# The expert rows are scaled by the gate row on their way out of PSUM, and their addition moves into the second block's program, beside the first pass of its feed-forward on half of the tokens

## The chip, the cores and the metric

The kernel runs on one core of one Trainium2 chip, in one launch. The metric is the device time of that core in microseconds. Before the change it is 2746.08 us, the median of three runs (2744.77 to 2746.16). The core has five instruction engines: TensorE (PE, with its weight loads as PEld), VectorE (DVE), ScalarE (ACT), GpSimd (POOL) and SyncE (SP), and sixteen DMA engines that all of them feed. Each engine runs its own stream of instructions in order and meets the others through semaphores.

## What is computed

Two transformer blocks follow each other on 512 tokens of 1024 features. The change sits at their seam: the last step of the first block is a mixture of experts, the first step of the second is a feed-forward layer. Cut to that:

```python
def _hier_moe(h, rg_w, rg_b, re_w, re_b, w1, w3, w2):
    ...                       # two of sixteen experts per token, gate = weight of each
    out = jnp.zeros_like(t)
    for e in range(N_EXPERTS):
        hid = jax.nn.silu(t @ w1[e]) * (t @ w3[e])
        out = out + gate[:, e:e + 1] * (hid @ w2[e])
    return out.reshape(shp)

def first_block(...):
    ...
        x = x + g_f[:, None] * _hier_moe(hf, ...)
    return x

def second_block(x, ...):
    for l in range(DEPTH_2):
        h = 0.5 * _swiglu(x, ffn_w_gate[l, 0], ffn_w_up[l, 0], ffn_w_down[l, 0])
        x = _layernorm_2(ALPHA * x + h, ln_g[l, 0], ln_b[l, 0])
        ...                   # mixer, layer norm, second feed-forward, layer norm
```

The row `g_f` (in the kernel `gf_row`) is one row of 1024 numbers that holds for every token, so it may be multiplied in before or after the two expert rows of a token are weighted and summed.

## The kernel before

Tokens lie on the 128 partitions, in four token blocks of 128 (`xtok[:, b, :]`). All products are taken in three passes of fp32r matmuls: each operand is split into a high part (made by ScalarE as a rounded copy, `..._hi`) and a low part (made by VectorE as the difference, `..._lo`). So every weight tile of 128x1024 fp32 (512 KB) costs one ScalarE instruction, then one VectorE instruction, and then TensorE may use it.

The expert stage. The tokens are sorted into blocks of 128 slots, each block of one expert; here there are 17 such blocks. A loop (`turn(j)` on ScalarE and VectorE, `Fori` on TensorE and SyncE) runs over them. Per block TensorE multiplies the rows by 8 tiles of `w1` and `w3` and, one block behind, the hidden rows by 4 tiles of `w2`, with six split tiles in flight. The result of a block stands in two PSUM banks (`PS[:, 6:8]`). In `store` ScalarE copies it to `y_buf` and stores it to a scratch tensor in HBM (`ys`, named `expert_rows` in the trace). Semaphore `e_y` tells TensorE that the PSUM banks are free, `e_st` that the store has landed, `e_all` that all have.

The addition. A program block of its own follows. GpSimd gathers from `ys`, by the slot numbers of each token, the first and the second expert row of each token block (8 indirect DMAs of 512 KB); per token block ScalarE scales the first by its gate, VectorE adds the second times its gate, multiplies by `gf_row`, and adds to `xtok`. TensorE and SyncE have no part in it. Then the first block's semaphores are cleared, with a barrier of all engines.

The second block. A small program block sets two constants on GpSimd (L1753, L1754), and then `ffn(0)` begins. SyncE loads four weight tiles (512 KB each, in runs of 512 bytes, `load_tile`, L1554); TensorE transposes the first 256 tokens (`transposes`, L1730), ScalarE and VectorE split the result (`turn_act` L1739, `turn_dve` L1745) into `xT_hi` and `xT_lo`; then TensorE does the units. A unit is a gate tile and an up tile against the tokens: unit 0 and unit 1 are the first two hidden tiles against the first 256 tokens (48 matmuls of 128x256 each), then come the transposes of the other 256 tokens, then units 2 and further. Each program block (`with nc.Block()`) begins when all engines have left the one before. Within a block every engine's order is the order in which its code is written; no scheduler changes it.

The lines that are spoken of below: `store` and its activation (L1367), `hidden` and `hidden_lo` (L1440, L1444), the split of an expert tile (L1004), the gathers (L1487), the four steps of the addition (L1504, L1494, L1496, L1498), the split of a tile in the second block (L1560 on ScalarE, L1564 on VectorE) and its products (L1568 to L1570).

## Time and profile before

| | us |
|---|---|
| median of three runs | 2746.08 |
| the profiled execution's own time | 2744.36 |
| its span | 2742.3 |
| TensorE busy | 2530.3 (92%) |
| VectorE busy | 1362.9 (50%) |
| ScalarE busy | 1014.2 (37%) |
| GpSimd busy | 93.5 (3%) |
| mean granted TensorE clock | 0.968 of full speed |

The times in the rows are microseconds from the start of the span. A timeline row gives start, length, engine, line, operation, output and inputs, shape and count, and in brackets how long the engine had been idle before it and what ended that. The length of an instruction is a little more than the distance to the next one when two follow without a wait, since their ends overlap. A row of stretches gives the busy time of each engine in the stretch, the granted clock of TensorE (1.00 is the upper of its two levels, 2.4 GHz, and 0.50 the lower, 1.2 GHz), the mean share of the DMA engines in use, and GB/s. A queue row gives packets, MB and share of the sixteen engines; q1 is what SyncE issues, q0 what GpSimd issues, q10 what ScalarE issues.

### The profile page before, as it was taken

Reading aid. Unit: us, or ns where it says so; the run is one execution under the profiler, and the core shown is the slowest. Engines: PE = TensorE matmul, PEld = TensorE weight load, DVE = VectorE, ACT = ScalarE, POOL = GpSimd, SP = SyncE. Lnnn points to the kernel's source line nnn. Section 1 sums busy time; section 2 is a strip of 40 time slices with the busy share of each in tenths; the row PEclk is TensorE's granted clock in tenths of the full one; section 3 lists DMA queues with packets and bytes.
Section 4 is the critical chain, followed back from the end, with each engine's and each line's share of the span. In section 5 each row is a group of like instructions: output and inputs, shape, how many; then the busy total and the mean of one; then the engine's idle time right before and its main releaser. Section 6 shows DMA issues by size and latency. Waiting matters only on the chain. (4 is left out here: it accounts for less than half of the span.)

```text
span 2742.3 us, 33585 instructions
## 1 busy us (share of the span) xinstructions
PE 2530.3 (92%) x12358; PEld 2076.9 (76%) x12358; DVE 1362.9 (50%) x2019; ACT 1014.2 (37%) x1469; POOL 93.5 (3%) x113
## 2 busy tenths in 40 slices
PE   8897794999959999999799999999999987999998
PEld 2576773788849888886688888798888866888886
DVE  0445655799954333367763332443323777623324
ACT  1325443788833222223632322233222345322221
POOL 0051001000010000000000000000000000000000
PEclk9999896999979999999999999999999998999999
DMA  9483256999944333331142333233334211323332
GB/s 373 152 239 108 104 230 242 336 398 412 411 184 120 97 99 93 120 89 46 42 116 77 99 95 97 85 108 93 98 94 121 80 62 33 107 84 99 92 96 73
DMA packets 319710, 391.13 MB, mean 143 GB/s; under 512 B 15306, under 2 KB 227946, under 8 KB 319613
## 3 DMA queue, kind: packets, MB, share of 16 engines
q1 hardware_dynamic: 307288, 347.16, 38.3%
q0 software_dynamic: 9024, 33.03, 3.4%
q10 hardware_dynamic: 3300, 9.62, 0.9%
q8 instruction: 64, 1.05, 0.2%
q14 instruction: 34, 0.27, 0.0%
HBM read 355.61 MB, written 41.95 MB: 145 GB/s over the span
## 5 line engine op out<-in xcount | busy, mean ns | idle before, releaser
L1568 PE MATMUL PS<-xT_hi,w_part_hi 128*128 128x512 f32 (+1 forms) x1472 | 556.9, 378 | 20.8 <-PEq L1784 8.3
L1569 PE MATMUL PS<-xT_lo,w_part_hi 128*128 128x512 f32 (+1 forms) x1472 | 555.7, 378 | 0.0
L1570 PE MATMUL PS<-xT_hi,w_part_lo 128*128 128x512 f32 (+1 forms) x1472 | 555.2, 377 | 0.0
L1564 DVE TENSOR_TENSOR w_part_lo<-w_raw,w_part_hi 128x1024 fp32r<-128x1024 f32 x126 | 154.2, 1226 | 369.3 <-ACT w_part_hi L1560 368.9
L1568 PEld LDWEIGHTS PS<-xT_hi,w_part_hi 128*128 128x128 f32 x1472 | 280.3, 190 | 74.6 <-DVE w_part_lo L1564 23.1
L1564 DVE TENSOR_TENSOR w_part_lo<-w_raw_more,w_part_hi 128x1024 fp32r<-128x1024 f32 x126 | 154.2, 1226 | 362.5 <-ACT w_part_hi L1560 362.1
L1570 PEld LDWEIGHTS PS<-xT_hi,w_part_lo 128*128 128x128 f32 x1472 | 280.3, 190 | 50.3
L1569 PEld LDWEIGHTS PS<-xT_lo,w_part_hi 128*128 128x128 f32 x1472 | 280.3, 190 | 49.5
L1560 ACT ACTIVATE w_part_hi<-w_raw 128x1024 fp32r<-128x1024 f32 x126 | 133.3, 1060 | 399.5 <-PE PS L1570 375.7
L1560 ACT ACTIVATE w_part_hi<-w_raw_more 128x1024 fp32r<-128x1024 f32 x126 | 133.3, 1060 | 388.4 <-PE PS L1570 380.8
L1568 PE MATMUL PS<-w_part_hi,h_hi 128*128 128x512 f32 x576 | 228.1, 396 | 0.0
L1569 PE MATMUL PS<-w_part_lo,h_hi 128*128 128x512 f32 x576 | 227.8, 395 | 0.0
L1570 PE MATMUL PS<-w_part_hi,h_lo 128*128 128x512 f32 x576 | 227.8, 395 | 0.0
L1004 DVE TENSOR_TENSOR xT_lo<-expert_w_raw,xT_hi 128x1024 fp32r<-128x1024 f32 x136 | 162.1, 1221 | 38.3 <-ACT xT_hi L1375 37.0
L1375 ACT ACTIVATE xT_hi<-expert_w_raw 128x1024 fp32r<-128x1024 f32 x132 | 138.3, 1059 | 62.8 <-PE PS L171 53.2
L1568 PE MATMUL PS<-xT_hi,h_hi 128*128 128x256 f32 (+1 forms) x512 | 158.8, 310 | 0.5 <-DVE h_lo L1564 0.5
L1570 PE MATMUL PS<-xT_hi,h_lo 128*128 128x256 f32 (+1 forms) x512 | 158.4, 309 | 0.0
L1569 PE MATMUL PS<-xT_lo,h_hi 128*128 128x256 f32 (+1 forms) x512 | 158.4, 309 | 0.0
L1814 ACT ACTIVATE h_hi<-hsum 128x512 f32 (+1 forms) x104 | 58.9, 567 | 202.4 <-DVE hsum L1866 202.4
L1570 PEld LDWEIGHTS PS<-w_part_hi,h_lo 128*128 128x128 f32 x576 | 108.3, 188 | 26.1
L1568 PEld LDWEIGHTS PS<-w_part_hi,h_hi 128*128 128x128 f32 x576 | 108.3, 188 | 26.0
L1569 PEld LDWEIGHTS PS<-w_part_lo,h_hi 128*128 128x128 f32 x576 | 108.3, 188 | 26.0
(475 smaller groups left out, 4215.5 us busy)
## 6 DMA issues: line engine op xcount, KB each, us to landing
expert_w_raw<-in_w SPq DMA_DIRECT2D x170, 512.0 KB, 7.6
wada<-in_w_ada SPq DMA_DIRECT2D x12, 2048.0 KB, 19.9
w_raw<-in_ffn_w_gate SPq DMA_DIRECT2D x44, 512.0 KB, 3.8
w_raw<-in_ffn_w_up SPq DMA_DIRECT2D x44, 512.0 KB, 3.8
w_raw_more<-in_ffn_w_gate SPq DMA_DIRECT2D x44, 512.0 KB, 3.8
w_raw_more<-in_ffn_w_up SPq DMA_DIRECT2D x44, 512.0 KB, 3.9
w_raw<-in_ffn_w_down SPq DMA_DIRECT2D x44, 512.0 KB, 3.8
w_raw_more<-in_ffn_w_down SPq DMA_DIRECT2D x44, 512.0 KB, 3.8
```

The lines of the kernel that those rows point to most:

```text
L1004: nc.vector.tensor_tensor(e_wlo(t.slot), e_raw(t.slot), e_whi(t.slot).bitcast(f32), ALU.subtract).then_inc(e_lo, 1)
L1375: nc.scalar.activation(e_whi(t.slot), e_raw(t.slot), ACT.Copy).then_inc(e_hi, 1)
L1560: nc.scalar.activation(t.hi, raw[t.n % 4], ACT.Copy).then_inc(w_hi, 1)
L1564: nc.vector.tensor_tensor(t.lo, raw[t.n % 4], t.hi.bitcast(f32), ALU.subtract).then_inc(w_lo, 1)
L1568: nc.tensor.matmul(out, a[0][a_at], b[0][b_at], start=first, stop=False, skip_group_check=True)
L1569: nc.tensor.matmul(out, a[0][a_at], b[1][b_at], start=False, stop=False, skip_group_check=True)
L1570: return nc.tensor.matmul(out, a[1][a_at], b[0][b_at], start=False, stop=last, skip_group_check=True)
L1814: nc.scalar.activation(h_hi[:, ds(w.i, 1), w.cols], hsum[:, w.two:w.two + 1, 0:w.width], ACT.Copy).then_inc(f["h_hi_ready"], 1)
```

## The change

There are five edits.

1. In the expert stage VectorE takes the block's result out of PSUM (`rows_out`) and multiplies it by `gf_row` as it does so; ScalarE only issues the store (`send`), three tile splits later than before. `rows_out(j - 1)` stands right behind `hidden_lo(j)`. At the end of the stage `rows_out(before_last)` stands ahead of `hidden_lo(n_blocks)` and of the splits of the last two tiles.
2. The program block of the addition goes, with `y_first` and `y_second`. The gathers write into the buffers of the expert weights (`expert_w_raw`, handed over as `S.y_rows`).
3. The addition stands in a new first program block of the second block's code: per token block two instructions on VectorE, `xtok += gate * row`, straight from the gathered rows.
4. In the same program block SyncE loads the first two tiles of the feed-forward, ScalarE and VectorE split them, and TensorE transposes the first 256 tokens when their two token blocks are added, and computes unit 0. On VectorE the order is: the splits of both tiles, token blocks 0 and 1, the low parts of the transposed tokens, token blocks 2 and 3.
5. The clearing of the semaphores and its barrier (`finish_first`) come after this program block. The program block of the two constants goes; they are set in the one of `ffn(0)`, where ScalarE waits for them. Tiles 2 and 3 are loaded by SyncE in that of `ffn(0)`, since their buffers (`w_raw_more`) are only allocated when the first block's have been freed.

```diff
@@ expert stage, GpSimd
+            pool.wait_ge(e_all, 1)
@@ expert stage, ScalarE
-            def store(n, done):
-                act.wait_ge(e_used, done)
-                act.wait_ge(e_st, 16 * n)
-                nc.scalar.activation(yb[:, :], PS[:, 6:8, :].rearrange("p a n -> p (a n)"), ACT.Copy).then_inc(e_y, 1)
+            def send(n):
                 act.wait_ge(e_y, n + 1)
                 act.dma_start(ys[ds(n * P - P, P), :], yb[:, :]).then_inc(e_st, 16)
...
                 hidden_hi(j)
-                if not first:
-                    store(j - 1, At(j, 11, 1).done)
                 for n in range(7, 10):
                     hi(At(j, n))
+                if not first:
+                    send(j - 1)
                 silu(j + 1, At(j, 3))
...
             hidden_hi(n_blocks)
-            store(before_last, Near(11).done)
-            store(n_blocks, Last(3).done)
+            send(before_last)
+            send(n_blocks)
@@ expert stage, VectorE
+            def rows_out(n, done):
+                dve.wait_ge(e_used, done)
+                dve.wait_ge(e_st, 16 * n)
+                V.tensor_tensor(yb[:, :], PS[:, 6:8, :].rearrange("p a n -> p (a n)"), gf_row[:, :], ALU.mult).then_inc(e_y, 1)
...
                 hidden_lo(j)
+                if not first:
+                    rows_out(j - 1, At(j, 11, 1).done)
                 for n in range(7, 12):
                     lo(At(j, n))
...
             hidden(n_blocks, Near(7))
+            rows_out(before_last, Near(11).done)
+            hidden_lo(n_blocks)
             lo(Last(2))
             lo(Last(3))
-            hidden_lo(n_blocks)
+            rows_out(n_blocks, Last(3).done)
@@ the program block of the addition
-            for b in range(TB):
-                dve.wait_ge(s_first, b + 1)
-                V.scalar_tensor_tensor(yB[:, b, :], yB[:, b, :], gates[:, 1, b:b + 1], yA[:, b, :], ALU.mult, ALU.add)
-                dve.drain()
-                V.tensor_tensor(yB[:, b, :], yB[:, b, :], gf_row[:, :], ALU.mult)
-                dve.drain()
-                V.tensor_tensor(xtok[:, b, :], xtok[:, b, :], yB[:, b, :], ALU.add)
...
@@ second block
+    with nc.Block() as block:
+        @block.sync
+        def _(sp):
+            for k in range(2):
+                load_tile(sp, ffn_tile(0, k), up_src(0, 0, k % 2, k // 2))
+        @block.gpsimd
+        def _(pool):
+            for b in range(TB):
+                for k in range(2):
+                    nc.gpsimd.indirect_dma_start(out=S.y_rows[:, 2 * b + k, :], ...).then_inc(y_in[b], 16)
+        @block.scalar
+        def _(act):
+            for k in range(2):
+                split_hi(ffn_tile(0, k))
+            for kc in range(KC):
+                turn_act(act, 0, 0, kc)
+        @block.vector
+        def _(dve):
+            def added(b):
+                dve.wait_ge(y_in[b], 32)
+                for k in range(2):
+                    last = nc.vector.scalar_tensor_tensor(xtok[:, b, :], S.y_rows[:, 2 * b + k, :], S.gates[:, k, b:b + 1], xtok[:, b, :], ALU.mult, ALU.add)
+                    if k == 0:
+                        dve.drain()
+                last.then_inc(rows_in, 1)
+            for k in range(2):
+                split_lo(ffn_tile(0, k))
+            added(0)
+            added(1)
+            for kc in range(KC):
+                turn_dve(dve, 0, 0, kc)
+            added(2)
+            added(3)
+        @block.tensor
+        def _(pe):
+            transposes(pe, 0, 0)
+            for k in range(2):
+                t = ffn_tile(0, k)
+                pe.wait_ge(w_lo, t.made)
+                for kc in range(KC):
+                    if k == 0:
+                        pe.wait_ge(xT_ready, kc + 1)
+                    last = product(PS[:, k, 0:CUT], (t.hi, t.lo), ...)
+                last.then_inc(w_used, 1)
+    S.finish_first()
@@ ffn(0)
                 def _(sp):
                     if s == 0:
-                        for k in range(4):
+                        for k in range(2, 4):
                             load_tile(sp, T(k), up_src(l, j, k % 2, k // 2))
```

The order of VectorE's instructions at the two places that matter. First the middle of a turn of the expert loop. Before, from the low part of the hidden rows on (`REGISTER_ALU` rows work out a semaphore count):

```order
L1444 TENSOR_TENSOR hidden_T_lo<-PS,hidden_T_hi 128x512 [waits ex_hT_hi]
L1003 REGISTER_ALU
L1004 TENSOR_TENSOR xT_lo<-expert_w_raw,xT_hi 128x1024 [waits ex_hi]
L1003 REGISTER_ALU
L1004 TENSOR_TENSOR w_part_lo<-expert_w_raw,w_part_hi 128x1024 [waits ex_hi]
```

The same place of the changed program:

```order
L1445 TENSOR_TENSOR hidden_T_lo<-PS,hidden_T_hi 128x512 [waits ex_hT_hi]
L1447 REGISTER_ALU
L1448 REGISTER_ALU [waits ex_used]
L1449 TENSOR_TENSOR y_buf<-PS,gf_row 128x1024 [waits ex_store]
L1003 REGISTER_ALU
L1004 TENSOR_TENSOR xT_lo<-expert_w_raw,xT_hi 128x1024 [waits ex_hi]
```

One instruction more stands between the hidden rows and the next tile, and it waits for TensorE's last product of the block before and for the landing of the store before.

Second, VectorE's way over the seam. Before, from the end of the expert stage (`L1264` leaves it; the three addition rows come four times, the first time is shown) to the first tiles of the feed-forward, in two pieces:

```order
L1264 UNCONDITIONAL_BRANCH
L1489 UNCONDITIONAL_BRANCH
L1494 SCALAR_TENSOR_TENSOR y_second<-y_second,gates,y_first 128x1024
L1496 TENSOR_TENSOR y_second<-y_second,gf_row 128x1024
L1498 TENSOR_TENSOR xtok<-xtok,y_second 128x1024
```

```order
L1481 UNCONDITIONAL_BRANCH
L1859 UNCONDITIONAL_BRANCH
L1564 TENSOR_TENSOR w_part_lo<-w_raw,w_part_hi 128x1024 x2
L1745 TENSOR_TENSOR xT_lo<-PS,xT_hi 128x256 x8
L1564 TENSOR_TENSOR h_lo<-w_raw_more,h_hi 128x1024 x2
```

The same way in the changed program, where `expert_w_raw` holds the gathered rows:

```order
L1264 UNCONDITIONAL_BRANCH
L1747 UNCONDITIONAL_BRANCH
L1544 TENSOR_TENSOR w_part_lo<-w_raw,w_part_hi 128x1024 x2
L1752 SCALAR_TENSOR_TENSOR xtok<-expert_w_raw,gates,xtok 128x1024 x4
L1718 TENSOR_TENSOR xT_lo<-PS,xT_hi 128x256 x8
L1752 SCALAR_TENSOR_TENSOR xtok<-expert_w_raw,gates,xtok 128x1024 x4
L1728 UNCONDITIONAL_BRANCH
```

The splits of the two weight tiles now stand ahead of the whole addition, where they stood behind it. SyncE's loads moved with them:

```order
L1264 UNCONDITIONAL_BRANCH
L1729 UNCONDITIONAL_BRANCH
L1534 DMA w_raw<-in_ffn_w_gate 128x8x128
L1534 DMA w_raw<-in_ffn_w_up 128x8x128
L1728 UNCONDITIONAL_BRANCH
L1826 UNCONDITIONAL_BRANCH
L1534 DMA w_raw_more<-in_ffn_w_gate 128x8x128
L1534 DMA w_raw_more<-in_ffn_w_up 128x8x128
```

Two of the four loads are issued at the same time as the gathers, the other two wait for the end of the new program block.

## Rows read from the trace of the kernel before

**Rows 1.** Timeline from the expert stage's end to the second block's start

```profile
782.37 0.49 PE L169 MATMUL PS<-xT_hi,hidden_T_hi 128*128 128x512 f32 x1 [1.79 <-ACT y_buf L1367]
...
788.27 1.02 ACT L1367 ACTIVATE y_buf<-PS 128x1024 f32<-128x1024 f32 x1 [6.14 <-PE PS L171]
...
793.18 0.99 POOL L1487 DMA_INDIRECT y_first<-expert_rows,slot_index  x1 [331.20 <-PEq L1481]
...
800.90 1.28 DVE L1494 SCALAR_TENSOR_TENSOR y_second<-y_second,gates,y_first 128x1024 f32<-128x1024 f32 x1 [18.96 <-ACT y_first L1504]
...
802.27 1.23 DVE L1496 TENSOR_TENSOR y_second<-y_second,gf_row 128x1024 f32<-128x1024 f32 x1
...
814.96 1.23 DVE L1498 TENSOR_TENSOR xtok<-xtok,y_second 128x1024 f32<-128x1024 f32 x1
817.70 0.10 POOL L1753 MEMSET ln_eps<- 128x1 f32 x1 [14.70 <-DVEq L1750]
...
818.23 0.40 SPq L1554 DMA_DIRECT2D w_raw<-in_ffn_w_gate  x1
...
818.27 3.65 PE L1730 MATMUL PS<-identity,xtok 128*128 128x128 f32 x16 [30.13 <-PEq L1750]
```

**Rows 2.** Timeline of the feed-forward's start, units 0 and 1

```profile
822.28 1.06 ACT L1560 ACTIVATE w_part_hi<-w_raw 128x1024 fp32r<-128x1024 f32 x1 [13.05 <-DMA w_raw<-in_ffn_w_gate]
823.37 1.23 DVE L1564 TENSOR_TENSOR w_part_lo<-w_raw,w_part_hi 128x1024 fp32r<-128x1024 f32 x1 [7.19 <-ACT w_part_hi L1560]
...
825.14 1.23 DVE L1564 TENSOR_TENSOR w_part_lo<-w_raw,w_part_hi 128x1024 fp32r<-128x1024 f32 x1 [0.54 <-ACT w_part_hi L1560]
826.28 2.73 DVE L1745 TENSOR_TENSOR xT_lo<-PS,xT_hi 128x256 fp32r<-128x256 f32 x8
...
826.84 0.55 PE L1568 MATMUL PS<-xT_hi,w_part_hi 128*128 128x256 f32 x1 [4.92 <-DVE xT_lo L1745]
...
834.22 0.19 PEld L1568 LDWEIGHTS PS<-xT_hi,h_hi 128*128 128x128 f32 x1
...
840.00 1.91 PE L1730 MATMUL PS<-identity,xtok 128*128 128x128 f32 x16
```

**Rows 3.** Stretches: time, busy per engine, granted clock, DMA share, GB/s

```profile
510.60:765.07 254.47, 252.56 (x1178) 209.31 (x1177) 227.13 (x211) 207.97 (x226) 0.00 (x0) 0.99 1.02 403
...
793.00:793.50 0.50, 0.00 (x0) 0.00 (x0) 0.00 (x0) 0.00 (x0) 0.32 (x1) 0.59 0.00 0
...
818.00:831.00 13.00, 7.80 (x37) 7.46 (x38) 6.96 (x12) 6.47 (x12) 0.00 (x0) 0.51 0.95 242
831.00:900.00 69.00, 69.00 (x489) 64.84 (x488) 23.13 (x38) 20.08 (x37) 0.00 (x0) 1.00 0.34 100
```

**Rows 4.** Timeline of VectorE in one turn of the expert loop

```profile
741.72 1.22 DVE L1434 TENSOR_TENSOR rows_T_lo<-PS,rows_T_hi 128x1024 fp32r<-128x1024 f32 x1
...
749.95 1.23 DVE L1004 TENSOR_TENSOR xT_lo<-expert_w_raw,xT_hi 128x1024 fp32r<-128x1024 f32 x1 [0.73 <-ACT xT_hi L1375]
...
756.48 1.23 DVE L1004 TENSOR_TENSOR xT_lo<-expert_w_raw,xT_hi 128x1024 fp32r<-128x1024 f32 x1 [0.77 <-ACT xT_hi L1375]
```

**Rows 5.** Stretches of 0.4 us: first and last with data of the gathers

```profile
794.80:795.20 0.40, 0.00 (x0) 0.00 (x0) 0.00 (x0) 0.00 (x0) 0.40 (x1) 0.50 0.73 92
...
807.20:807.60 0.40, 0.00 (x0) 0.00 (x0) 0.33 (x2) 0.00 (x0) 0.00 (x0) 0.50 0.21 82
```

**Rows 6.** Queues from 369 to 371 us, weight load beside GpSimd's large store

```profile
q0 software_dynamic: 136, 0.56, 67.8%
q1 hardware_dynamic: 136, 0.28, 35.7%
```

**Rows 7.** Queue of SyncE from 822 to 824 us, weight tiles alone

```profile
q1 hardware_dynamic: 1134, 0.57, 113.7%
```

**Rows 8.** DMA issues from 359 to 405 us: KB each, median us to landing

```profile
w_raw<-in_w_out SPq DMA_DIRECT2D x6, 512.0 KB, 8.9
```

**Rows 9.** DMA issues from 2 to 4 us, while SyncE's large loads begin

```profile
b_adaT<-in_b_adaT ACTq DMA_DIRECT2D x1, 24.0 KB, 7.0
```

81 lines of the change are left out of this document (33 added, 48 removed).

## The prediction

> **What bounds the kernel now.** I read the page first: TensorE is busy for 92% of the span, so a change pays where TensorE stands idle. Then the granted clock and busy times by stretch, and at the seam the timeline, which shows who waits for whom; last the DMA queues there.
>
> In the expert loop TensorE is busy 252.56 of 254.47 us, with VectorE (227.13) and ScalarE (207.97) below it [rows 3]. At the seam it does nothing from its last expert product (ScalarE takes the result at 788.27) to its first transpose at 818.27, and little until its first product at 826.84 [rows 1, 2]. After 831 it is busy 69.00 of 69.00 us at full clock [rows 3]. So whatever moves the end of unit 1 (840.00, where the transposes of the other tokens start [rows 2]) moves the end of the kernel by as much. The seam is a chain: store of the last expert rows, barrier, gathers from 793.18, addition on VectorE from 800.90 to 814.96 + 1.23 = 816.19, clearing and barriers to 818.23, load of a weight tile, its split, unit 0, unit 1.
>
> **The expert loop.** `rows_out` adds one VectorE instruction per turn. The trace has its shape, 128x1024 out of PSUM with a second operand: 1.22 us [rows 4], 1.14 to the next one, as 825.14 to 826.28 between rows of this length [rows 2]. In a turn VectorE is idle 0.73 us right behind the place of the insertion, and 0.77 us later [rows 4]; over the stretch it is idle 254.47 - 227.13 = 27.3 us in some 14 turns, 1.9 a turn. The 1.14 us fit: the next tile is late by some 0.4 us, and the second pause takes that up. TensorE's last product of the block before, which `rows_out` waits for, stands ahead of the transposes of the hidden rows in TensorE's own order, so this wait is over when it is reached. ScalarE loses the 1.02 us copy [rows 1]; it is not the bound, and its `send` stands behind three splits, by which time the row is written. Loop: 0 (bounds: 0 and, if only half of a turn's idle time could be used, 0.2 x 15 = 3 us).
>
> **The stage's end.** Before the last four tiles TensorE waited 1.79 us for ScalarE's copy [rows 1], which stood behind the high part of the hidden rows. VectorE is free earlier, does the scaling first and the low part after it: I work out 0.2 us gained. The last result takes 1.22 instead of 1.02 us and one hop between engines: 0.1 to 0.2 lost. Together 0.
>
> **The new program block.** Before, 23 us lie between 793.18 and 816.19, all without TensorE. Now the addition is 8 instructions on VectorE instead of 12 (and ScalarE's four are gone), and TensorE has unit 0 beside its second half. But VectorE's first two instructions are the splits of the two weight tiles, so no row is added before the second tile has landed. When it lands is the term on which the sign hangs.
>
> The gathers move data from 794.8 to 807.6, 12.8 us, alone on the DMA engines [rows 5]. The loads now run beside them on another queue. What sharing looks like is in the trace: from 369 to 371 us, with a large store on q0 in 4 KB packets and a load on q1 in 2 KB packets, each queue moves 136 packets [rows 6]: the engines take one packet of each in turn, whatever its size. Such a load landed after 8.9 us [rows 8], and one of only 24 KB beside SyncE's large loads after 7.0 [rows 9]; a weight tile beside three others needs 822.28 - 818.23 = 4.05 us [rows 2]. The feed-forward's tiles come in the smallest packets: 1134 packets for 0.57 MB in 2 us [rows 7], 503 bytes each, so a tile is 1040 packets and two are 2080, against 8 x 144 = 1152 of the gathers. One for one, the gathers end while some 700 to 900 packets of the tiles are still to come, and the second tile lands last of all. Its time then follows from the work alone: 2080 packets at 567 per us are 3.7 us of all engines, behind 12.8 us of gathers: 807.6 + 3.7 = 811.3. The head start of SyncE's loads and the pauses in the gathers take some 0.5 us off, the time from last byte to semaphore puts it back. I take 811.3. Bounds: 812.5 (no overlap gained, 0.9 for the semaphore) and 799 (the tiles served first).
>
> The Trainium skill, "DMA: Bandwidth & Descriptors", section "Queues, rings and completion order", says that an engine goes round its queues by whole packets, typically of 9 to 17 descriptors. If a turn of q1 were nine runs of 512 bytes, the two tiles would be through early, and the sum would be that of the first rival. The trace has equal counts of 4 KB and 2 KB pieces [rows 6] and so speaks for turns of one piece; no row has it for pieces of 512 bytes.
>
> From the landing, step by step:
> - ScalarE's split to VectorE's: 823.37 - 822.28 = 1.09; VectorE's to its next: 1.14 [rows 2]. 813.5.
> - Token blocks 0 and 1, four instructions of 1.28 us: 802.27 - 800.90 = 1.37 within a pair (a drain between them [rows 1]), 1.2 to the next pair (not in the trace; between 1.14 and 1.28): 5.2. 818.7.
> - TensorE's 16 transposes: 3.65 [rows 1]. 822.4. Those of unit 0 follow, beside VectorE.
> - VectorE's eight low parts take 2.73, 0.34 each [rows 2]; three are done under the transposes, five and a hop remain: 2.0. 824.4.
> - Token blocks 2 and 3: 5.2. 829.6. Unit 0 took 834.22 - 826.84 = 7.38 us, half of it at the low clock [rows 2, 3]; from 822.4 it ends at 829.8. It is hidden, just: nothing is left of the cover, and if it starts late or stays at the low clock, it takes over.
> - Clearing and barriers: 817.70 - 816.19 = 1.5 to the next program block [rows 1]; that of the constants (817.70 to 818.23) no longer stands between. 831.1. ScalarE's new wait for the constants ends long before its splits.
> - Tiles 2 and 3 are only issued now: 4.05 + 1.09 + 1.23 + a hop = 6.4 to TensorE's first product of unit 1. 837.5. Before, these tiles were loaded with the first two and stood ready when unit 0 ended; this wait is new. Behind TensorE stands everything; VectorE and ScalarE do unit 0's sums meanwhile.
> - Unit 1. TensorE has been idle for some 8 us. The clock stood at 0.59 five us after the stop at 788 and at 0.51 over 818 to 831 [rows 3], so it is at the low level again, and unit 1 takes what unit 0 took, 7.38, not the 840.00 - 834.22 = 5.78 of before. 844.9.
>
> Against 840.00 that is 4.9 us later; with the stage's end 4.8. The gain is there (the addition and unit 0 overlap, the constants' block is gone), and more than that is given back by the late tile, the second wait for tiles and the clock.
>
> The profiled execution's 2744.36 us (span 2742.3) plus 4.8 is 2749.2; it stands 1.7 under the median of the runs, so on the median I forecast 2746.1 + 4.8 = 2750.9.
>
> **The rivals.**
>
> *Faster: the tiles get through beside the gathers.* If the engines share by bytes, or serve eight small packets to one large, the second tile lands near 799 and is split when the rows of token block 0 arrive. Then the rows bound: block 1's are half way through the gathers, 794.8 + 6.4 + 3.7 us of the tiles' traffic + 0.5 = 805.4. Addition of block 1 2.6, hop 0.1, transposes and low parts 5.7, blocks 2 and 3 5.2, crossing 1.5, tiles 6.4, unit 1 7.4: 834.3, 5.7 us earlier, 2740.4. It decides from a landing before 806, where the chain comes out even. For it: 512-byte packets beside 4 KB ones are nowhere in the trace. Against it: [rows 6, 8, 9]. The rule of the Trainium skill named above would lead here.
>
> *Slower by more: the cover of unit 0 is gone, or the clock stays low.* If the clock does not rise within unit 0 after the transposes, unit 0 takes up to 2 x 5.78 = 11.6 us from 822.4, and the block ends at 834.0 instead of 829.8: up to 4 us more. The same in unit 1. For it: the 3.65 us of transposes before did not lift the clock. Against it: unit 0 itself did. With half of it 2753, with all 2755.
>
> *Slower: VectorE bounds the expert loop.* It decides from 1.9 us more a turn. If the wait for the landing of the store or PSUM traffic costs that, each 0.3 us a turn is 4.5 us over 15 turns: 2755. Against it: the idle time in [rows 4], and that a store has a whole turn to land.
>
> *The change doesn't do what it says* would be unit 0 not lying beside the addition: a case of the second rival.
>
> **How the numbers follow.** Chances: forecast 0.70, its own range 2748.5 to 2753; faster rival 0.15; unit 0 or the clock 0.10; VectorE in the loop 0.05. 0.2% of the time is 5.5 us, about what a measurement can tell from no change. The forecast lies under it by 0.7, with some 1.3 of error from the landing, the pair's spacing and the crossing: 0.3 of its 0.70 is over, 0.21. With the two slow rivals 0.15 more: slower 0.35. Of the faster rival some 0.6 is beyond 5.5 us: 0.09. The rest, 0.56, is within 0.2%. For the range I leave out most of the faster rival and the far end of the slow ones: 2742 to 2755.
>
> **What would show it.** In the changed profile: the loop's TensorE share as before and VectorE's pause behind the new row gone (right) or waits of TensorE for VectorE there (wrong). The wait of ScalarE for the second weight tile at the seam, ending near 811, after the last gather; 799 would be the faster rival. VectorE's eight additions in two groups, the second ending near 829.6; TensorE's last product of unit 0 within a microsecond of that. A gap of some 8 us on TensorE ahead of unit 1, ended by the split of tile 2, and unit 1 some 7.4 us long at a clock that starts at the lower level. The prediction is wrong if the second tile lands before 806, or if the loop's turns are longer than before.

## The result, and the profile after

The forecast was wrong, on the wrong side and outside its range. The changed kernel takes 2733.76 us (median of six runs, 2731.67 to 2735.27) where the kernel before takes 2744.19 beside it (six runs, 2739.72 to 2746.16): the ratio is 0.9962, 95% interval [0.9952, 0.9972], so some 10 us faster where 4.8 slower was forecast. The profiled execution of the changed kernel took 2734.6 us, its span is 2732.5.

The first view is the timeline over the seam, the one that answers to [rows 1] and [rows 2].

```profile
780.25 0.50 PE L169 MATMUL PS<-xT_hi,hidden_T_hi 128*128 128x512 f32 x1 [1.65 <-DVE hidden_T_lo L1445]
...
785.62 0.40 PE L171 MATMUL PS<-w_part_hi,hidden_T_lo 128*128 128x512 f32 x1
786.15 1.23 DVE L1449 TENSOR_TENSOR y_buf<-PS,gf_row 128x1024 f32<-128x1024 f32 x1 [3.77 <-PE PS L171]
...
790.67 0.40 SPq L1534 DMA_DIRECT2D w_raw<-in_ffn_w_gate  x1
791.12 0.58 SPq L1534 DMA_DIRECT2D w_raw<-in_ffn_w_up  x1
791.41 0.98 POOL L1738 DMA_INDIRECT expert_w_raw<-expert_rows,slot_index  x1 [328.86 <-POOLq L1264]
...
794.81 1.06 ACT L1540 ACTIVATE w_part_hi<-w_raw 128x1024 fp32r<-128x1024 f32 x1 [15.59 <-DMA w_raw<-in_ffn_w_gate]
...
796.57 1.06 ACT L1540 ACTIVATE w_part_hi<-w_raw 128x1024 fp32r<-128x1024 f32 x1 [0.71 <-DMA w_raw<-in_ffn_w_up]
797.66 1.23 DVE L1544 TENSOR_TENSOR w_part_lo<-w_raw,w_part_hi 128x1024 fp32r<-128x1024 f32 x1 [0.54 <-ACT w_part_hi L1540]
...
799.12 5.21 DVE L1752 SCALAR_TENSOR_TENSOR xtok<-expert_w_raw,gates,xtok 128x1024 f32<-128x1024 f32 x4 [0.24 <-DMA expert_w_raw<-expert_rows,slot_index]
...
804.39 3.68 PE L1703 MATMUL PS<-identity,xtok 128*128 128x128 f32 x16 [18.38 <-DVE xtok L1752]
...
810.19 5.19 DVE L1752 SCALAR_TENSOR_TENSOR xtok<-expert_w_raw,gates,xtok 128x1024 f32<-128x1024 f32 x4
816.87 0.37 SPq L1534 DMA_DIRECT2D w_raw_more<-in_ffn_w_gate  x1
...
823.19 0.58 PE L1548 MATMUL PS<-xT_hi,h_hi 128*128 128x256 f32 x1 [8.50 <-DVE h_lo L1544]
...
830.52 1.91 PE L1703 MATMUL PS<-identity,xtok 128*128 128x128 f32 x16
```

The line that decides is ScalarE's second split of a tile. It starts at 796.57, released by the DMA of the up tile: the second tile had landed 5.4 us after its issue. That is 796.57 - 791.41 = 5.2 us behind the first gather, while the forecast has 811.3 - 793.18 = 18.1. VectorE then stood ready for the rows of token block 0 before they came (0.24 us of idle time, ended by the gathers) and added both first token blocks in one piece.

The stretch behind that row came as worked out. From the first addition to the end of unit 1 the forecast has 844.9 - 813.5 = 31.4 us; the trace has 830.52 - 799.12 = 31.40. From the first gather to the end of unit 1 it was 840.00 - 793.18 = 46.82 before, 51.7 in the forecast, and is 830.52 - 791.41 = 39.11.

The second view is the DMA queues of the changed kernel in four stretches of one microsecond: 793 to 794, 795 to 796 (two queues), 796 to 797 and 805 to 806. The columns are packets, MB and share of the sixteen engines; q1 is SyncE's tiles, q0 the gathers.

```profile
q1 hardware_dynamic: 680, 0.34, 113.2%
...
q1 hardware_dynamic: 337, 0.16, 69.0%
q0 software_dynamic: 39, 0.16, 50.5%
...
q0 software_dynamic: 110, 0.41, 103.2%
...
q0 software_dynamic: 95, 0.34, 85.0%
```

The gathers were issued at 791.41 and move all but nothing until 795.2 (one packet). q1 has the engines to itself until its 2080 packets are nearly through, and only then q0 begins. In the one microsecond in which both move, 337 packets stand beside 39: this is no sharing packet for packet. Alone, in the kernel before, their first data came 1.6 us after the issue (793.18 to 794.80 [rows 1, 5]). And the second surprise: the delay of the gathers costs next to nothing. They end at 806.35, 14.9 us after their first issue; before it was 14.4 (793.18 to 807.6), though their first data come 2.2 us later after the issue than before. Before, they had run alone and thin, 139 packets in the two microseconds from 795, with the engines 78.7% busy; now they run at some 110 a microsecond, with the engines full from 796 on.

```profile
q0 software_dynamic: 139, 0.52, 78.7%
...
q0 software_dynamic: 219, 0.81, 98.5%
```

(These two are the kernel before, from 795 to 797 and from 805 to 807.) So 3.7 us of DMA work slipped into a time in which the gathers were still being issued.

The third view is busy time per stretch, which answers to [rows 3]; the columns are the same.

```profile
510.60:765.07 254.47, 253.51 (x1187) 209.71 (x1186) 243.77 (x228) 201.51 (x213) 0.00 (x0) 1.00 1.02 406
...
809.00:811.00 2.00, 2.00 (x15) 2.00 (x15) 2.00 (x5) 0.60 (x3) 0.00 (x0) 0.77 0.00 0
811.00:815.00 4.00, 3.69 (x31) 3.48 (x30) 3.85 (x4) 0.00 (x0) 0.00 (x0) 1.00 0.00 0
815.00:823.00 8.00, 0.00 (x0) 0.00 (x0) 1.46 (x2) 1.45 (x2) 0.24 (x2) 0.61 0.67 178
...
825.00:827.00 2.00, 2.00 (x12) 2.00 (x11) 0.99 (x3) 1.72 (x3) 0.00 (x0) 0.50 1.20 294
827.00:829.00 2.00, 2.00 (x19) 2.00 (x19) 2.00 (x2) 0.98 (x2) 0.00 (x0) 1.00 1.17 303
831.00:900.00 69.00, 69.00 (x451) 63.21 (x449) 21.80 (x35) 19.55 (x35) 0.00 (x0) 1.00 0.31 88
```

In the expert loop VectorE's 16.6 us more (243.77 against 227.13) cost TensorE nothing. At the seam the clock rises within unit 0, falls in the 8.5 us in which TensorE waits for tiles 2 and 3, and rises again within unit 1. After 831 TensorE is always busy, as before.

**A yardstick for the seam.** GpSimd clears a buffer when the second block's mixer begins, in every kernel of this case. Between the first gather and this row lie only the seam and the same feed-forward. The rows of before, then of after:

```profile
1199.44 0.15 POOL L2069 MEMSET glu_padded_l<- 128x60 f32 x1 [381.50 <-POOLq L1784]
```

```profile
1189.97 0.15 POOL L2102 MEMSET glu_padded_l<- 128x60 f32 x1 [372.85 <-POOLq L1818]
```

That is 1199.44 - 793.18 = 406.26 us before and 1189.97 - 791.41 = 398.56 after: the seam gave 7.7. The spans of the two profiled executions differ by 9.8 us: 7.7 at the seam, 1.8 ahead of it (the first gather comes that much earlier) and 0.3 behind. The medians differ by 10.4. The experiments below are read by this yardstick, since a whole run scatters by 3 us and more on either side of the seam. In two profiles of the changed kernel (experiment 10 is the second) the yardstick differs by 0.8 us, so a smaller step of one profile is not read as a gain or a loss.

### The profile page after: what moved, and what is told of

Read it like the earlier page. It is cut to its first block and busy times, and to the rows that moved or that the text cites. A ratio compares the mean times of both kernels' runs of the same rounds, so it can differ in the third digit from the quotient of the medians.

```text
span 2732.5 us, 33564 instructions
## 1 busy us (share of the span) xinstructions
PE 2529.3 (93%) x12358; PEld 2075.8 (76%) x12358; DVE 1376.9 (50%) x2032; ACT 999.1 (37%) x1448; POOL 94.8 (3%) x113
```

## The experiments

**1. The scaling alone.** The kernel before, with edit 1 only. The addition stays as it was and multiplies by the gate row a second time, so this kernel's result is not that of the program; it is for its time alone.

```diff
 @@ kernel before, ScalarE and VectorE of the expert stage
-                    store(j - 1, At(j, 11, 1).done)
+                    send(j - 1)                          # three splits later
+            def rows_out(n, done): ...                   # VectorE, as in the changed kernel
```

> The kernel before with the first edit alone: VectorE scales the expert rows out of PSUM in the expert stage, ScalarE only issues the store. The addition stays as it was, its multiplication by the gate row too (so the row is multiplied in twice). Theory: the edit is worth nothing, the 2 us by which the expert loop of the changed profile was shorter are waits that fell in one turn of before by chance; median within 1.5 us of before, and the loop's turns 17.9 us long but for one or two. Rival: the edit itself shortens the loop, through the later stores or through ScalarE's lighter load: 2 to 3 us below before, with no turn over 18.5 us in its profile. Second rival, from the prediction: VectorE bounds the loop, turns over 18.2 us throughout, 5 us above before.

Measured: 2740.31 us (12 runs) beside 2742.27 of the kernel before (25 runs), ratio 0.9993 [0.9985, 1.0002]. The yardstick:

```profile
789.19 0.98 POOL L1492 DMA_INDIRECT y_first<-expert_rows,slot_index  x1 [330.06 <-PEq L1486]
...
1195.46 0.15 POOL L2074 MEMSET glu_padded_l<- 128x60 f32 x1 [381.33 <-POOLq L1789]
```

406.27, as before to 0.01 us. The expert loop is not measurably longer or shorter; the 2 us by which the median lies lower cannot be told from none by the interval, though they lie just outside the 1.5 us that was expected.

**2. The scaling undone.** The changed kernel with ScalarE's copy and store in their old place. The gate row is then multiplied in nowhere: the kernel leaves that product out.

```diff
 @@ changed kernel, ScalarE and VectorE of the expert stage
-            def send(n):
+            def store(n, done): ...                      # the copy on ScalarE, as before
-            def rows_out(n, done): ...                   # VectorE
```

> The changed kernel with the first edit undone: ScalarE copies and stores the expert rows as before, and the gate row is multiplied in nowhere (the new addition has no place for it). Theory: as the changed kernel, 10 us below before, since the scaling is hidden in the loop and its removal frees nothing on the path. Rival (the edit shortens the loop): 2 to 3 us slower than the changed kernel, 7.5 to 8.5 below before.

Measured: 2734.31 us (6 runs), 0.997 [0.9958, 0.9982], yardstick 398.02. Without VectorE's multiplication the gain is the same. Edit 1 is needed to take the gate row out of the addition, and by itself moves nothing that can be measured.

**3. The loads after the rows.** The two tiles are issued only when the rows of token block 0 have landed. It makes the second tile land about where the forecast has it, if by another way: the gathers have the engines first, and the tiles are issued 6.7 us behind the first gather and not 0.7 us ahead of it.

```diff
         @block.sync
         def _(sp):
+            sp.wait_ge(y_in[0], 32)
             for k in range(2):
```

> The changed kernel, but SyncE issues the two weight tiles only when both rows of token block 0 have landed, near 799 us, when the gathers have a full queue. Theory (the queue that comes first is served first, and once both are under way they take packets in turn): the tiles' first data come some 4 us after their issue, they move packet for packet with the gathers until these end near 806, and the second tile lands near 809.5, 10 us after its issue. VectorE's additions wait behind it: unit 1 ends some 13 us later than in the changed kernel, 3 us above before. Rival (small packets are served well beside large ones, which is why the tiles were early in the changed kernel): the tiles land 5.4 us after issue as when alone, near 804.6, and the kernel is 1.5 us below before.

Measured: 2747.94 us (10 runs), 1.0017 [1.0006, 1.0028], slower than the kernel before. Timeline:

```profile
790.63 0.99 POOL L1739 DMA_INDIRECT expert_w_raw<-expert_rows,slot_index  x1 [329.35 <-POOLq L1264]
...
797.31 0.40 SPq L1534 DMA_DIRECT2D w_raw<-in_ffn_w_gate  x1
797.75 0.58 SPq L1534 DMA_DIRECT2D w_raw<-in_ffn_w_up  x1
...
809.73 1.06 ACT L1540 ACTIVATE w_part_hi<-w_raw 128x1024 fp32r<-128x1024 f32 x1 [0.33 <-DMA w_raw<-in_ffn_w_up]
...
811.96 5.20 DVE L1753 SCALAR_TENSOR_TENSOR xtok<-expert_w_raw,gates,xtok 128x1024 f32<-128x1024 f32 x4
```

And its queues, from 799 to 800, 800 to 801, 801 to 802 and 803 to 804:

```profile
q0 software_dynamic: 98, 0.35, 91.6%
...
q0 software_dynamic: 87, 0.30, 75.2%
q1 hardware_dynamic: 107, 0.05, 18.7%
...
q1 hardware_dynamic: 324, 0.17, 55.2%
q0 software_dynamic: 56, 0.22, 53.1%
...
q0 software_dynamic: 93, 0.35, 88.4%
q1 hardware_dynamic: 111, 0.06, 18.9%
```

The tiles, issued at 797.31, move nothing until 800.1; then both queues move, and the tiles take the engines when the gathers are nearly through (from 806 to 807 q1 moves 534 packets and q0 23). In five of the six microseconds from 800 to 806 the tiles move 96 to 124 packets and the gathers 87 to 95, nearly one for one as the forecast has it; from 801 to 802 it is nearly six packets of the tiles to one of the gathers. In experiment 6, where two tiles are issued behind the gathers as well, it is 477 to 26 from 806.5 to 807.5. So one packet each in turn is no rule of this program even when both queues move. The up tile is split at 809.73, 19.1 us behind the first gather, where the forecast has 18.1 and the changed kernel 5.2. Of the 13.9 us between the two kernels some 7.4 are the later issue itself and some 6.5 the time that the tile takes longer from its issue (12.0 us against 5.4). The yardstick is 1202.66 - 790.63 = 412.03: 5.8 over the kernel before, for a forecast of 4.9, and 13.5 over the changed kernel. So what follows a late tile was sized rightly; that the tile would be late when it is issued ahead of the gathers was false. That the tiles share one for one from their first packet on, which is why the forecast had them late, no run shows. No run issues the tiles just behind the first gather either, so how much of their lead they need is not shown.

**4. Unit 0 back in the feed-forward's program block.** The changed kernel without the overlap that the change is named for.

```diff
             transposes(pe, 0, 0)
-            for k in range(2): ...                       # unit 0 in the new program block
     S.finish_first()
 ...
-                    if s:
-                        unit(Unit(0), 0)
+                    unit(Unit(0), 0)
                     unit(Unit(1))
```

> The changed kernel with unit 0 taken back to the feed-forward's program block; loads, splits, transposes and additions stay in the new block. Theory: the overlap of unit 0 with the addition is worth nothing, since TensorE then waits 6.3 us for tile 2, which unit 0 would fill, and since unit 1 would come at the full clock: new block ends as before near 815.4, unit 0 from 816.9 to 824.3, unit 1 to 830.1, 0.4 us before the changed kernel, 10 below before. Rival (the overlap is what the change gains by): 7.4 us slower than the changed kernel, 3 us below before.

Measured: 2733.14 us (6 runs), 0.9968 [0.9957, 0.998], yardstick 1185.84 - 787.14 = 398.70: the same. TensorE's rows at unit 0 and at the first product of unit 1:

```profile
812.91 0.55 PE L1548 MATMUL PS<-xT_hi,w_part_hi 128*128 128x256 f32 x1 [9.00 <-PEq L1490]
...
820.73 0.28 PE L1548 MATMUL PS<-xT_hi,h_hi 128*128 128x256 f32 x1
```

Unit 0 now stands in the time in which TensorE had waited for tiles 2 and 3, and it lifts the clock: unit 1 follows without a gap and takes 826.39 - 820.73 = 5.66 us, not 7.33. The overlap of unit 0 with the addition is worth nothing here, since what it saves is waited away behind it. Where this kernel's 7.6 us come from can be read off its profile. From the last addition to unit 0's first product it was 826.84 - 816.19 = 10.65 us before and is 812.91 - 811.22 = 1.7: tiles and transposed tokens stand ready, and the constants' program block (0.5 us, 817.70 to 818.23 before) is gone. That is 9.0 gained. From the first gather to the last addition it takes 811.22 - 787.14 = 24.1 us, before 23.0: 1.1 lost. Units 0 and 1 take 13.48 us together, before 13.16: 0.3 lost.

**5. Rows first on VectorE.** As experiment 3, but the additions of token blocks 0 and 1 stand ahead of the splits.

```diff
-            for k in range(2):
-                split_lo(ffn_tile(0, k))
             added(0)
             added(1)
+            for k in range(2):
+                split_lo(ffn_tile(0, k))
```

> As e3_loads_after_rows (loads issued when token block 0 has landed), and on VectorE token blocks 0 and 1 are added ahead of the splits of the two tiles. Theory: the 13 us that the late tiles cost in e3 are the additions standing behind them on VectorE; with the additions first, they are done by 802.5, the tiles still land near 808 and 809.7, the low parts follow until 814.7, token blocks 2 and 3 until 819.9, and ffn(0) begins near 821.4 instead of 829.7: 8 us faster than e3, 2740, a little below before. Rival (the late tiles cost through TensorE's unit 0 and not through VectorE's order): no faster than e3 by more than 2 us.

Measured: 2742.33 us (10 runs) beside 2744.85 (21 runs), 0.9993 [0.9984, 1.0002]; yardstick 1194.49 - 790.24 = 404.25, which is 7.8 less than experiment 3. The tiles are as late (the up tile is split 18.8 us behind the first gather), so 7.8 of the 13.5 us lie in the order on VectorE: the addition waited behind splits that it does not need. That a late tile holds up the addition was the second half of the forecast's mechanism, and it holds.

**6. Tiles 2 and 3 early.** The changed kernel, with tiles 2 and 3 loaded in the new program block into the buffers of tiles 0 and 1, once token block 1 is in. Tiles 4 and 5 go into the same two buffers and wait until tiles 2 and 3 have been split (not shown in the diff).

```diff
-            for k in range(2):
-                load_tile(sp, ffn_tile(0, k), ...)
+            for k in range(4):
+                if k == 2:
+                    sp.wait_ge(y_in[1], 32)
+                load_tile(sp, Unplaced(k), ...)
```

> The changed kernel, with tiles 2 and 3 loaded in the new program block too, into the buffers that tiles 0 and 1 have left, when token block 1 has landed; tiles 4 and 5 then wait for their splits. Theory: the load's 4 us leave the path between the new block and unit 1, the split of tile 2 ends 2.5 instead of 6.3 us after the block's start, TensorE idles 4.8 us instead of 8.5, and unit 1 takes 5.8 us if the clock is kept over this, 7.4 if not: 3.7 to 5.3 us faster than the changed kernel, 2729.5. Rival: the loads slow the gathers of token blocks 2 and 3, or tiles 4 and 5 are late for unit 2; then no gain, or under 2 us.

Measured: 2732.11 us (6 runs), 0.9949 [0.9935, 0.9963], yardstick 1188.03 - 792.44 = 395.59, 3.0 under the changed kernel. TensorE's first product of unit 1:

```profile
820.33 0.58 PE L1553 MATMUL PS<-xT_hi,h_hi 128*128 128x256 f32 x1 [5.34 <-DVE h_lo L1549]
```

And the stretch behind it:

```profile
820.00:825.00 5.00, 4.67 (x22) 4.67 (x23) 2.17 (x4) 0.68 (x3) 0.00 (x0) 0.50 0.64 181
```

The wait is 5.34 us instead of 8.50; the expectation has 4.8. What remains of it is the last 1.4 us of VectorE's addition, the barrier and the splits. It was still enough for the clock to fall to its lower level: unit 1 took 828.58 - 820.33 = 8.25 us, against 7.33 and 8.08 in the two profiles of the changed kernel. At the seam the gain is 3.0 us over the first of these profiles and 3.8 over the second, where 3.7 to 5.3 were expected; in the medians it is 1.7.

**7. The clock kept.** The changed kernel with 6 transposes behind unit 0 and 46 ahead of unit 1 that nothing reads.

```diff
+            for _ in range(6):
+                nc.tensor.transpose(PS[:, 3, 0:P], xtok[:, 0, 0:P], ident[:, :])
     S.finish_first()
 ...
+                        for _ in range(46):
+                            nc.tensor.transpose(PS[:, 3, 0:P], xtok[:, 0, 0:P], ident[:, :])
                     unit(Unit(1))
```

> The changed kernel with 6 transposes more behind unit 0 and 46 ahead of unit 1, into a PSUM bank that nobody reads, so that TensorE works through most of its 8.5 us of waiting. Theory: unit 1 starts at the same time, at the full clock, and takes 5.8 instead of 7.3 us: 1.5 us faster, 2732.2. Rival: the clock has nothing to do with it (the low rate is that of a first unit whose weights or tokens are late), or the barrier's pause lets it fall all the same: no gain, or up to 1 us of loss where the transposes outlast the wait.

Measured: 2735.78 us (10 runs), 0.997 [0.996, 0.998]; yardstick 398.09. No gain that can be told, though unit 1 took 828.31 - 822.74 = 5.57 us at the upper level. The tiles landed later, VectorE waiting 7.73 us for the first of them where it waits 6.54 in the changed kernel, so the 1.8 us won in unit 1 are mostly lost ahead of it. The delay is in the load and not in the barrier: SyncE issues tile 2 1.5 us behind the last addition in both kernels (815.23 behind 813.73, 816.87 behind 815.38), but ScalarE's split of it starts 5.1 us behind the issue here (820.37) and 4.0 there (820.83). In experiments 3, 4, 5 and 10 it is 4.0 too. Whether the extra transposes are the reason is not shown.

**8. Both.** Experiment 6 with 6 and 16 such transposes.

> e6_tiles23_early with 6 transposes behind unit 0 and 16 ahead of unit 1. Theory: as e6 with the clock certainly kept: unit 1 takes 5.8 us, 5.3 us faster than the changed kernel, 2728.5. If e6 keeps the clock by itself, the same as e6.

Measured: 2732.24 us (6 runs), 0.9947 [0.9932, 0.9962]. Stretches:

```profile
815.00:818.00 3.00, 1.40 (x13) 1.19 (x12) 1.22 (x1) 0.25 (x1) 0.24 (x2) 1.00 0.00 0
818.00:821.00 3.00, 2.59 (x23) 2.35 (x22) 2.16 (x2) 2.03 (x3) 0.00 (x0) 1.00 0.02 5
821.00:825.00 4.00, 4.00 (x37) 4.00 (x37) 0.96 (x3) 1.44 (x2) 0.00 (x0) 1.00 0.88 254
```

The clock stays at its upper level through the barrier, unit 1 takes 825.69 - 820.12 = 5.57 us, and the yardstick is 1185.52 - 792.31 = 393.21: 13.05 under the kernel before, 5.35 under the changed one, as expected. With tiles 2 and 3 early the kept clock is worth 2.4 us at the seam (395.59 to 393.21), where by itself it was worth 0.5 in experiment 7. The median shows only 1.5 us of the 5.35.

**9. The next tiles in free buffers.** Experiment 8 with tiles 4 and 5 in the two buffers that the feed-forward's program block adds.

```diff
     def raw_of(n):
-        return raw[n % 2] if n in (2, 3) else raw[n % 4]
+        return raw[n % 2] if n in (2, 3) else raw[(n + 2 * (n > 3)) % 4]
```

> The kernel of the last experiment (tiles 2 and 3 loaded in the new program block once token block 1 is in, 6 and 16 extra transposes that keep the clock up), with one change: tiles 4 and 5 go into the two buffers that are free in the feed-forward's program block, so their loads no longer wait for the splits of tiles 2 and 3. Theory (what was given back lay at tiles 4 and 5): their loads are issued as soon as the program block begins, some 1.5 to 2 us earlier than 820.1 and 821.2 of the last experiment; ScalarE's waits of 2.00 and 1.86 us for them go, and TensorE's two waits of 0.7 us in all with them. From the first gather to the end of unit 1 it stays at 33.4, and the time after unit 1 falls by 0.7 to 1 us: 2731.3 where the last one had 2732.2. Rival (the 2.8 us given back lie elsewhere behind unit 1): waits gone, time as before.

Measured: 2732.59 us (7 runs) beside 2743.98 (18 runs), 0.996 [0.9944, 0.9976]; yardstick 1184.62 - 790.95 = 393.67. Nothing moved: SyncE issued tile 4 at 818.56, with unit 1's first product (818.59), and ScalarE waited 2.17 and 1.53 us for the two tiles. The edit had missed its aim. The buffers were free, but SyncE's wait for the splits of tiles 2 and 3 was still in `load_tile`. So the theory had not been tried.

**10. The changed kernel again**, beside experiment 9.

> The changed kernel as it is, on the same chip as the experiment before it, so that the two are compared with the same runs of the kernel before. Theory: 0.9962 of the kernel before, as in its first runs, and 2 to 3 us above the experiment with the early tiles. Rival (the early tiles bring nothing that can be told from the program's own scatter): the two lie within 1 us.

Measured: 2733.94 us (12 runs), 0.9968 [0.9956, 0.9981], yardstick 1187.39 - 788.03 = 399.36. The median is 1.35 us above that of experiment 9, between the 2 to 3 of the theory and the 1 of the rival; neither is settled. On the yardstick experiment 9 is 5.7 under it.

**11. The next tiles unheld.** Experiment 9 without that wait.

```diff
     def load_tile(sp, t, src):
         if t.n >= 6:
             sp.wait_ge(w_lo, t.room)
-        elif t.n >= 2:
+        elif t.n in (2, 3):
             sp.wait_ge(w_lo, t.n - 1)
```

> Experiment 9 put tiles 4 and 5 into buffers that are free, but SyncE still waited for the splits of tiles 2 and 3 before it issued them, so its theory was not put to the test. Here that wait is left out for tiles 4 and 5 (nothing reads or writes their buffers then). Theory (they are late because of that wait): their loads are issued as soon as the program block begins, about 1.9 us ahead of the first product of unit 1 instead of with it, ScalarE's waits of 2.2 and 1.5 us for them shrink by as much; from the first gather to the clearing ahead of the mixer 392.5 to 393.5 us (393.2 and 393.7 in the two experiments before), since TensorE waited only 0.7 us for them. Rival (the loads are slow for another reason): the waits of ScalarE stay as they are.

Measured: 2728.88 us (4 runs) beside 2743.8 (7 runs), 0.994 [0.9921, 0.9959]. SyncE, ScalarE and TensorE at the start of the feed-forward:

```profile
816.49 0.37 SPq L1539 DMA_DIRECT2D w_raw_more<-in_ffn_w_gate  x1
...
818.89 0.38 PE L1553 MATMUL PS<-xT_hi,h_hi 128*128 128x256 f32 x1 [0.41 <-DVE h_lo L1549]
...
821.40 1.06 ACT L1545 ACTIVATE h_hi<-w_raw_more 128x1024 fp32r<-128x1024 f32 x1 [0.64 <-DMA w_raw_more<-in_ffn_w_gate]
```

The load goes 2.4 us ahead of unit 1's first product, ScalarE waits 0.64 and 0.75 us, and the yardstick is 1183.70 - 791.05 = 392.65. The theory holds for the waits, and the yardstick is where it put it. The 1.0 us under experiment 9 is little more than the two profiles of the changed kernel differ by, so the yardstick alone would not show it.

**12. The same kernel again.**

> The kernel of experiment 11 once more, in more rounds, since it had four runs only. Theory (the 6 us gained at the seam over the changed kernel reach the end): ratio to the kernel before 0.994 to 0.995, with an interval that ends below 0.9962, the changed kernel's ratio; from the first gather to the clearing ahead of the mixer 392.7 us. Rival (the four runs were a lucky draw, as the program scatters by 3 us): 0.9955 to 0.996, as experiment 9.

Measured: 2730.11 us (8 runs) beside 2743.83 (13 runs), 0.9951 [0.9935, 0.9967]; yardstick 1183.66 - 790.83 = 392.83. The ratio lies just above the 0.994 to 0.995 that were expected and the interval reaches above 0.9962, so by its own runs this expectation is missed, if narrowly; the rival's 0.9955 to 0.996 lies within the interval. The yardstick is as expected.

| kernel | yardstick, us | against before | ratio of the whole |
|---|---|---|---|
| before | 406.26 | | |
| 1 scaling alone | 406.27 | 0.0 | 0.9993 |
| changed | 398.56, 399.36 | -7.7, -6.9 | 0.9962, 0.9968 |
| 2 scaling undone | 398.02 | -8.2 | 0.997 |
| 3 loads after rows | 412.03 | +5.8 | 1.0017 |
| 4 unit 0 back | 398.70 | -7.6 | 0.9968 |
| 5 rows first | 404.25 | -2.0 | 0.9993 |
| 6 tiles 2, 3 early | 395.59 | -10.7 | 0.9949 |
| 7 clock kept | 398.09 | -8.2 | 0.997 |
| 8 both | 393.21 | -13.05 | 0.9947 |
| 9 tiles 4, 5 in free buffers | 393.67 | -12.6 | 0.996 |
| 11, 12 next tiles unheld | 392.65, 392.83 | -13.6, -13.4 | 0.994, 0.9951 |

The kernel of experiments 11 and 12 beats the kernel before and the changed one. Its twelve runs have a median of 2729.1 us, the eighteen of the changed kernel (its first six and experiment 10) 2733.8; the means differ by 4.5 us, with 2.1 to 6.8 as the interval of 95% from redrawing the runs. Experiments 10 and 12 alone give 4.0, with 0.7 to 7.1. At the seam it gains 5.7 to 6.7. Experiments 6, 8 and 9 lie between: they gain 3 to 5.4 us at the seam and 1.2 to 1.7 in their medians, and the intervals of their ratios overlap those of the changed kernel.

How much the program scatters away from the seam shows between the two mixers, from this clearing to the next, over the same instructions in all kernels (in experiments 9, 11 and 12 with other buffers for the tiles): 951.63 and 952.08 us in the two profiles of the changed kernel, 952.66 and 956.14 in the two of the last kernel, 958.18 in experiment 9, where the granted clock over 1200 to 1400 was 0.93 and not 0.96 as in the first profile of the changed kernel. One kernel alone shows 3.5 us of it. But all five profiles with early tiles 2 and 3 lie above both of the changed kernel, so that some of their gain is given back behind the seam is not excluded.

## Why the prediction was wrong, point by point

- **What bounds the kernel.** Right: behind the end of unit 1 1902.0 us follow where 1902.3 did.
- **The expert loop, 0.** Right: TensorE is busy 253.51 of 254.47 us, VectorE's first pause in a turn (0.73 us) is gone and the later one is 0.51 us instead of 0.77; experiment 1 has the same loop by itself and is not slower.
- **The stage's end, 0.** From the start of the last product to the first gather 791.41 - 785.62 = 5.79 us, before 5.43: 0.4 lost, where 0.1 to 0.2 was said. The wait ahead of the last four tiles is 1.65, as forecast within 0.1 (1.79 less 0.2). Together 0.2 worse than the 0 of the forecast.
- **The landing of the second tile, 811.3.** This is the step that failed. It took the equal counts of [rows 6] as the rule for the whole time in which two queues have work, and put the head start of SyncE's loads at 0.5 us. Measured 796.57, 5.2 us behind the first gather and not 18.1. What the runs show in its place is a wait of the newcomer: a transfer that comes when another queue has work moves its first data late, and the other goes on alone until then. The gathers of the changed kernel waited 3.8 us from issue to first data instead of 1.6, the tiles of experiment 3 2.8 instead of 1.1, those of experiment 6 (tile 2, issued at 802.74) 2.4. The tiles were issued 0.74 and 0.29 us ahead of the first gather, so they would have had data 1.2 us ahead of it even if it had been alone, and by 795.2 nine tenths of their 2080 packets were through. Experiment 3 turned the order round and cost 13.5 us. The first queue is not served to its end: in experiment 3 the tiles move from 800.1, and the gathers end only after 806. Why the newcomer waits is not shown.
- **The bound of 799** (the tiles served first) was named as an end of the range of this term, but the sum was taken from near the other. Put on the forecast's own scale, 5.2 us behind a first gather at 793.18, the landing is at 798.3, a little beyond this bound. The row that would have spoken for it was in the trace of before, shortly after [rows 6]: the queues from 375 to 377 us and from 377 to 379 us, behind a weight load that SyncE issued at 372.9.

```profile
q0 software_dynamic: 198, 0.81, 99.7%
...
q0 software_dynamic: 143, 0.59, 71.8%
q1 hardware_dynamic: 117, 0.24, 30.8%
```

  There the newcomer moved nothing for 4.2 us (its first packets come at 377.1) while the other queue had the engines full. The forecast read [rows 8, 9] as "slow beside other traffic" and not as "late to start when another is under way", which for tiles that are issued first has the opposite sign.
- **From the landing on.** Right in each of these terms: the pair of token blocks 5.21 for 5.2, transposes 3.68 for 3.65, low parts and hop 810.19 - 804.39 - 3.68 = 2.1 for 2.0, crossing 816.87 - 815.38 = 1.5, tiles 823.19 - 816.87 = 6.3 for 6.4, unit 1 at the low clock first, 7.33 for 7.38.
- **Unit 0 "hidden, just".** Right as to the time of its end: its last product starts at 814.41, and VectorE ends at 815.38. It took 7.0 us for 7.38. But by experiment 4 it need not have been hidden at all.
- **The faster rival.** The path that it works out from an early landing is the one that happened; its reason for the early landing (engines that share by bytes, or eight small packets to one large) is not what the second view shows, where the tiles are nearly through before the gathers move at all. Its price was 5.7 and the seam gave 7.7. It let the gathers be 3.7 us later for the tiles' traffic; by the second view that cost them 0.5. Its chance of 0.15, and 0.09 for faster, was the error of judgement that goes with the failed step. The Trainium skill, "DMA: Bandwidth & Descriptors", section "Queues, rings and completion order", has an engine go round its queues by packets of several descriptors, and pointed to this side. The result lies on this side, but no run shows that it came by this rule: with both queues moving, experiment 3 has 111 pieces of 512 bytes beside 93 of 4 KB in one microsecond and 324 beside 56 in another.
- **The 2.7 us that are not the seam's** (10.4 - 7.7) were not in the forecast. In the profiled executions 1.8 us lie ahead of the seam. In that of before one turn of the loop took 21.65 us instead of 17.9, behind a wait for a load of the slots' tokens; in the changed one the longest behind the first was 18.92, and in experiment 10, the same kernel, every whole turn behind the first took 17.9 and the first gather came 3.4 us earlier still.

```profile
536.40 0.91 PE L1308 MATMUL PS<-identity,slot_tokens 128*128 128x128 f32 x5 [1.91 <-DMA slot_tokens<-slot_rows]
```

  Experiment 1 has the changed loop and a median 2.0 us lower, experiment 2 the old one and the changed kernel's full gain. The two don't point the same way, and both lie within the scatter, so the edit is not shown to be its cause.

## What to carry to other kernels

When transfers meet on different queues, ask first which of them moves data first, and only then how they share: the same two tiles cost 13.5 us more when they were issued some 7 us later. In this kernel 1 MB of tiles issued just ahead of 4 MB of gathers was nearly free (0.5 us at the gathers' end), since such gathers take their time to be issued; behind the burst it lands last, and then nothing that can run should be queued behind its consumer (7.8 us here). Overlap pays only if what comes behind it is ready: with unit 0 in its old place the seam was as short, and the wait behind it had to be taken away tile by tile, and the clock kept up over it, before some 6 us more came at the seam (4.5 in the whole time).

## What the runs showed of the hardware

- A transfer issued while another queue has work moves its first data 2.4 to 4.2 us after its issue: 791.41 to 795.2 (gathers behind two tiles), 797.31 to 800.1 (tiles behind gathers, experiment 3), 802.74 to 805.1 (the same, experiment 6), 372.90 to 377.1 (a weight load behind a store, kernel before); alone it is 1.6 us for the gathers and about 1.1 for a tile (790.67 to 791.8).
- With both queues moving, the packets of 512 bytes and of 4 KB do not stand in one ratio: 111 beside 93, 324 beside 56 (experiment 3), 477 beside 26 (experiment 6, 806.5 to 807.5), one microsecond each.
- Eight gathers of 144 packets end 14.4 and 14.9 us after the first is issued, whether they run alone from the start (139 packets in two microseconds, engines 78.7% busy) or begin to move only 3.8 us after the issue (110 in one, engines full).
- The next program block begins on TensorE 1.5 to 1.6 us behind VectorE's last addition in experiments 7, 8, 9 and 11. TensorE's own wait over the seam of the two blocks was 1.60 us in experiment 8, 2.09 in experiment 11 and 2.15 in experiment 12, and the granted clock stayed at 1.00 behind it; it was 2.33 us in experiments 7 and 9, and the clock was at its lower level for a time behind it (0.50 from 817 to 819 in experiment 7, 0.59 over the same stretch in experiment 9). The wait differs since TensorE's extra transposes end 0.04 us before VectorE's last addition in experiment 8 and 0.8 us before it in experiment 9.
